# Sparse-attention encoder step: value products with high and low values side by side, their two parts added on VectorE, the division by the sums on GpSimd

## The chip, the cores and the metric

The kernel runs on one core of one Trainium2 chip. The metric is the device time of one execution in microseconds (us), lower is better. "VectorE" is the engine that the profile calls DVE, "ScalarE" is ACT, "GpSimd" is POOL, "TensorE" is PE (PEld are its weight loads), and SP's queue issues most DMAs.

## What is computed

One layer of an encoder for 1024 prompt rows and 32 sample rows. The part that matters here is the attention: for each query the chosen keys (at most 256, by an indexer) are kept by a mask, and the result is a softmax over them times the values.

```
logits = jnp.einsum('bthd,btkhd->bthk', q, kg).astype(jnp.float32) * (HEAD_DIM ** -0.5)
logits = jnp.where(valid[:, :, None, :], logits, -jnp.inf)
p = jax.nn.softmax(logits, axis=-1)
return jnp.einsum('bthk,btkhd->bthd', p.astype(v.dtype), vg)
...
h = x + jnp.concatenate([attn, sgu], axis=-1) @ w_out
```

There are 8 heads of 64 columns. All is float32; the kernel carries a number as two 16-bit parts, a high one and the low rest, and multiplies high by high, high by low and low by high.

## The kernel before

After the projections (up to about 474 us of the span) comes the attention, up to about 662 us, and then the output projection and the feed-forward part, in which TensorE is nearly always busy. The change lies in the attention.

**Jobs.** The attention goes by tiles of 128 queries, in the order of `ATT_TILES`: prompt tiles 0, 1, 2, then the sample rows (`LAST`), then prompt tiles 3 to 7. Prompt tile t sees (t + 1) * 128 keys. A job is one tile and one head (for the sample rows four heads at once), so there are 66: jobs 0 to 7 are tile 0, 8 to 15 tile 1, 16 to 23 tile 2, 24 and 25 the sample rows, 26 to 33 tile 3, and so on to 58 to 65 for tile 7. Each engine runs its own list of the jobs in order; nothing overtakes within an engine.

**One job.** TensorE makes the logits (`qk`, L1046). VectorE adds the mask, takes the maximum (`peak`, L1941). ScalarE takes the exponential and its sum (`exp`, L1531). Then, by groups of up to four blocks of 128 keys: TensorE transposes the weights (`turn`, L1069), ScalarE copies the high part (`pt_cast`, L1542), VectorE makes the low part (`pt_low`, L1952), and two groups later TensorE multiplies by the values (`pv`, L1099). For each block of keys and each head these are three matmuls of 64 columns: high weights by high values, high weights by low values, low weights by high values, all added up in the same 64 columns of PSUM. Four heads, that is half a tile, share a PSUM bank.

**End of half a tile.** When four heads are done, VectorE's `normalise` (L1964) reads the bank, multiplies by the reciprocal sums `rinv` and writes the half to `o32` in SBUF; it stands at the group two after the half's last. There are 18 such halves.

**End of a tile.** Three jobs after a tile's last, ScalarE copies the high part of `o32` (`o_cast`, L1549) and GpSimd makes the low part (`o_low`, L834). Then TensorE transposes both for the output projection (L1066), and VectorE and ScalarE copy them out. `o_cast` stands in ScalarE's list ahead of that job's `pt_cast`.

**What else GpSimd does here.** In jobs 0 to 13 it makes low parts of cached keys and values (`cached_low`, L820); TensorE's `turn_cached` (L1110) and ScalarE's `cached_turned` (L1553) wait for those of the keys. From job 26 it prepares the output weights piece by piece: `out_piece_scale` (L840) two jobs ahead, then ScalarE's high part (`piece_hi`, L438), which waits for the scaling, then `out_piece_low` (L845). The scalings stand at jobs 26, 31, 36, 41, 46, 51, 56 and 61. VectorE, besides, makes the masks of later tiles in jobs 0 to 20 (`mask_step`, L1903 to L1918).

Of the kernel before, what the change touches and what calls it, by code (L numbers as in the profile page):

```python
# [32 lines left out]
ALU = mybir.AluOpType  # L33
# [3 lines left out]
P = 128  # L37
# [9 lines left out]
HD = 64  # L47
# [53 lines left out]
def encoder_step(nc, a):  # L101

    ctx = ExitStack()
    with ctx:
        M = ctx.enter_context(nc.sbuf_tensor("M", [P, 209600 // 4], F32))

        def sem(name):
            return ctx.enter_context(nc.semaphore(name))
# [68 lines left out]
        PTs = [view(RW, 2048 * i, [2, 512], F16) for i in range(3)]  # L177
# [30 lines left out]
        def tiny(n):  # L208
            v = small[:, _n[0]:_n[0] + n]
            _n[0] += n  # L210
            return v
# [17 lines left out]
        rinv = [tiny(HEADS) for _ in range(2)]  # L229
# [6 lines left out]
        def bank(b):  # L236
            return PS[:, b, :]
# [32 lines left out]
        mask_ready = sem("mask_ready")  # L270
        qk_done, logit_max, exp_done = sem("qk_done"), sem("logit_max"), sem("exp_done")
        pt_turned, pt_hi, pt_ready, pv_done = sem("pt_turned"), sem("pt_hi"), sem("pt_ready"), sem("pv_done")
        rs_inv, o_ready = sem("rs_inv"), sem("o_ready")
        o_hi, o_lo = sem("o_hi"), sem("o_lo")
        o_scaled = sem("o_scaled")
        q_packed = sem("q_packed")
# [172 lines left out]
        def heads(v, n=HEADS):  # L449
            return v.rearrange("p (h d) -> p h d", h=n)  # L450
# [35 lines left out]
        NJ = len(JOBS)  # L486
# [5 lines left out]
        def half_of(j):  # L492
            return 2 * ATT_TILES.index(JOBS[j][0]) + JOBS[j][1] // 4
# [17 lines left out]
        TILE_AT = {t: ATT_TILES.index(t) for t in range(NT)}  # L511


        groups, g_first = [], []
# [9 lines left out]
        NG = len(groups)  # L524
# [7 lines left out]
        def o_bank(j):  # L532
            return 6 + JOBS[j][1] // 4
# [9 lines left out]
        def o32_of(i):  # L543
            return o32[ATT_TILES[i] == LAST]

        NORM_AT = {g_first[j + 1] - 1 + PV_LAG: j for j in HALF_END}

        ALL_STORES = [sum(par(cC[n], x) == p for n in ("ki", "k", "v") for x in range(NT)) +
                      (par(cC["vs"], LAST) == p) for p in range(2)]
# [121 lines left out]
        def _(pool):  # L671
# [154 lines left out]
            for i in range(PACK):  # L826
                for lo, hi in ((0, i * DEC), ((i + 1) * DEC, P)):
                    for h in (range(i, HEADS, PACK) if hi > lo else ()):
                        last = pool.memset(qT[:, LAST, :, h, lo:hi], 0.0)
                        last.then_inc(q_packed, 1)  # L830

            def o_low(i):
                pool.wait_ge(o_hi, i + 1)
                pool.tensor_tensor(ohl[:, 1, :], o32_of(i), ohl[:, 0, :], ALU.subtract).then_inc(o_lo, 1)  # L834
# [7 lines left out]
            def out_piece_low(i):  # L842
# [2 lines left out]
                pool.tensor_tensor(wl[wbuf(c)][:, off:off + ks * width], stage[piece_slot[i]][:, 0:ks * width],  # L845
                                   wh[wbuf(c)][:, off:off + ks * width], ALU.subtract).then_inc(w_split, 1)

            for j in range(NJ):
                if j + 2 < 16:
                    cached_low(j + 2)  # L850
                if j + 2 in OUT_PIECES:
                    out_piece_scale(OUT_PIECES[j + 2])
                if j in OUT_PIECES:
                    out_piece_low(OUT_PIECES[j])
                if j - (MIX_LAG - 1) in TILE_END:
                    o_low(TILE_END.index(j - (MIX_LAG - 1)))
            o_low(NT - 1)

            def t_blocks(f, x, n):
# [40 lines left out]
        def _(pe):  # L900
# [172 lines left out]
            def pv(g):  # L1073
                j, b0, nb = groups[g]
                if b0 is None:
                    return
                t, h = JOBS[j]
                if h % 4 == 0 and half_of(j) >= 2:
                    pe.wait_ge(o_ready, half_of(j) - 1)
                parts = ((g, b0, nb),)  # L1080
                if t == LAST:


                    if b0 + nb < S_OF[t] // P:
                        return
                    parts = tuple((x,) + groups[x][1:] for x in range(g_first[j], g + 1))
                if j == PACKS[0]:
                    pe.wait_ge(kc_lo, 16)
                for x, _, _ in parts:
                    wait_low(pe, x)  # L1090
                rows = rows_of(t)
                for hd in (range(h, h + PACK) if t == LAST else (h,)):
                    o = bank(o_bank(j))[0:rows, (hd % 4) * HD:(hd % 4 + 1) * HD]
                    for r, b, i in ((pv_count[x] % 3, b1 + i, i) for x, b1, n in parts for i in range(n)):
                        v = (Vs if t == LAST and b < 8 else V)[:, b, hd]
                        q0 = i * P + (hd - h) * rows
                        end = b == S_OF[t] // P - 1
                        for n, (sp, sv) in enumerate(((0, 0), (0, 1), (1, 0))):
                            last = pe.matmul(o, PTs[r][:, sp, q0:q0 + rows], v[:, sv, :],  # L1099
                                             start=(b == 0 and n == 0), stop=(end and n == 2),  # L1100
                                             skip_group_check=True)
                last.then_inc(pv_done, len(parts))

            pe.wait_ge(evac_done, NC * NT)
# [639 lines left out]
        def _(dve):  # L1744
# [38 lines left out]
            for ti, t in enumerate(SCORE_TILES):  # L1783
                S = S_REAL[t]
                half = S // 2
# [24 lines left out]
            for t in SCORE_TILES[:-1]:  # L1810

                o = SC_OFF[t]
                dve.memset(scores[0:CHUNK, o + S_OF[t] - CHUNK:o + S_OF[t]], INADMISSIBLE)
            o = SC_OFF[LAST - 1]
# [70 lines left out]
            for j in range(ON_DVE, NS):  # L1885
                o, S = SC_OFF[SCORE_TILES[j]], S_REAL[SCORE_TILES[j]]
# [65 lines left out]
                dve.tensor_tensor(r[:, 1, 0:x * P], bank(pt_bank(g))[:, 0:x * P], r[:, 0, 0:x * P],  # L1952
                                  ALU.subtract).then_inc(pt_ready, 1)

            def normalise(j):

                i, half = divmod(half_of(j), 2)
                dve.wait_ge(pv_done, pv_count[g_first[j + 1]])
                dve.wait_ge(rs_inv, j + 1)
                if JOBS[j][0] == LAST:  # L1960
                    dve.wait_ge(kc_turned, 8)
                elif i and half == 0:
                    dve.wait_ge(o_lo, i - (ATT_TILES[i - 1] == LAST))
                dve.tensor_tensor(heads(o32_of(i)[:, half * 256:half * 256 + 256], 4),  # L1964
                                  heads(bank(o_bank(j))[:, 0:256], 4),
                                  rinv[i % 2][:, half * 4:half * 4 + 4].unsqueeze(2).broadcast_to([P, 4, HD]),
                                  ALU.mult).then_inc(o_ready, 1)

            for i in range(EARLY_MASKS):
                for k in range(7):  # L1970
# [4 lines left out]
            for j in range(NJ):  # L1975
                if j < 7 * (NS - EARLY_MASKS):
                    mask_step(EARLY_MASKS + j // 7, j % 7)
                t, h = JOBS[j]
                ri = rinv[TILE_AT[t] % 2]
                if j + 3 < NJ:  # L1980
                    peak(j + 3)
                dve.wait_ge(exp_done, j + 1)
                if t == LAST:

                    S = S_REAL[t]
                    if j == PACKS[0]:
                        dve.memset(ri, 1.0)
                    dve.reciprocal(rpack[j % 2], rs[:, j % 4:j % 4 + 1]).then_inc(rs_inv, 1)
                    dve.wait_ge(rs_inv, j + 1)
                    dve.tensor_scalar(LP[j % 4][:, 0:S], LP[j % 4][:, 0:S], rpack[j % 2], None,  # L1990
                                      ALU.mult).then_inc(p_scaled, 1)
                else:
                    dve.reciprocal(ri[:, h:h + 1], rs[:, j % 4:j % 4 + 1]).then_inc(rs_inv, 1)
                for g in range(g_first[j], g_first[j + 1]):
                    pt_low(g)
                    if g in NORM_AT:
                        normalise(NORM_AT[g])
            normalise(NJ - 1)
            pt_low(NG - 1)


# [235 lines left out]
```

## Time and profile before

| what | value |
|---|---|
| median of 3 runs | 1440.9 us (1438.02 to 1442.58) |
| profiled execution, its own time | 1443.37 us |
| span of the profiled execution | 1441.6 us |
| granted clock of TensorE, mean | 0.951 of 2.4 GHz |
| TensorE busy | 1293.2 us (90%), 10636 matmuls |
| VectorE busy | 816.8 us (57%) |
| ScalarE busy | 717.5 us (50%) |
| GpSimd busy | 498.9 us (35%) |

The shares are means over the whole program; the attention takes some 190 us of it, and there no engine is busy all the time. Times in the rows are counted from the start of the span.

### The profile page before, as it was taken

The numbers are of one execution on the slowest core, as the hardware profiler recorded it, in microseconds if no ns is written. First come the engines' busy times: TensorE is split into PE (matmuls) and PEld (weight loads), VectorE is DVE, ScalarE is ACT, GpSimd is POOL, SyncE is SP. The second block draws the span as 40 slices with busy tenths as digits, with TensorE's granted clock in tenths as the row PEclk, the third lists the DMA queues.
The fourth block names the chain that finished last, engine by engine and source line by source line (L and its number), as shares of the span: only waits on it lengthen the run. The fifth ranks groups of instructions, "written<-read, shape, count | busy, mean of one in ns | idle before, by whom it ended". The sixth has DMA issues, their size and how long they took to land.

```text
span 1441.6 us, 29366 instructions
## 1 busy us (share of the span) xinstructions
PE 1293.2 (90%) x10636; PEld 928.2 (64%) x10636; DVE 816.8 (57%) x1495; ACT 717.5 (50%) x1408; POOL 498.9 (35%) x542
## 2 busy tenths in 40 slices
PE   6868887999996666798997999999999998999997
PEld 3443333544443445565555888888888887888886
DVE  5324675889988565896656555666565552212022
ACT  5455788888784844893434444444444441001011
POOL 5872436367258531443003333333333300000001
PEclk9988999999999579999998999999999999999999
DMA  6121001212100310114231222112222127211013
GB/s 240 45 64 33 15 3 44 59 37 83 66 18 0 88 37 17 45 31 140 88 107 39 60 58 58 47 42 56 58 58 58 29 91 205 65 60 38 0 31 91
DMA packets 81597, 86.70 MB, mean 60 GB/s; under 512 B 6768, under 2 KB 63120, under 8 KB 81520
## 3 DMA queue, kind: packets, MB, share of 16 engines
q1 hardware_dynamic: 76112, 75.07, 18.1%
q10 hardware_dynamic: 4992, 9.51, 1.8%
q0 software_dynamic: 416, 1.08, 0.2%
q8 instruction: 49, 0.80, 0.2%
q14 instruction: 28, 0.23, 0.0%
HBM read 72.34 MB, written 13.31 MB: 59 GB/s over the span
## 4 chain that ended last, share of the span: by engine, by line
PE 55%; DVE 5%; ACT 4%; issue 2%; POOL 1%; DMA 1%; SPq 1%; POOLq 0%; ACTq 0%; DVEq 0%
PE PS L1189 29%; PE PS L1246 15%; PE PS L1152 6%; DVE M L1952 1%; PE PS L1069 1%; PE PS L1046 1%; DVE M L1941 1%; PE PS L1099 1%; ACT M L1542 1%; DMA M<-in_w_down 1%; ACT M L1531 1%; SPq L653 1%; PE PS L1233 1%; PE PS L1166 0%; PE PS L1066 0%
## 5 line engine op out<-in xcount | busy, mean ns | idle before, releaser
L1189 PE MATMUL PS<-M 128*128 128x264 f16 x3696 | 420.8, 278 | 9.6 <-ACT M L1646 9.6
L1189 PEld LDWEIGHTS PS<-M 128*128 128x128 f16 x3696 | 363.2, 98 | 66.6 <-ACT M L1646 10.2
L923 PE MATMUL PS<-M 128*128 128x512 f16 (+1 forms) x1512 | 309.4, 366 | 0.5 <-DVE M L1754 0.4
L1246 PE MATMUL PS<-M 128*128 128x256 f16 x2112 | 233.2, 274 | 6.6 <-DVE M L2166 6.6
L923 PEld LDWEIGHTS PS<-M 128*128 128x128 f16 (+1 forms) x1512 | 139.8, 104 | 153.1 <-issue 13.9
L1246 PEld LDWEIGHTS PS<-M 128*128 (+1 forms) x2112 | 207.2, 98 | 32.2 <-issue 7.5
L1833 DVE TENSOR_SCALAR_CACHE_REDUCE M<-M,small 128x384 f16<-128x384 f32 (+5 forms) x162 | 132.9, 881 | 0.8
L872 POOL TENSOR_TENSOR M<-M 128x264 f32<-128x264 f32 x44 | 34.7, 789 | 283.4 <-ACT M L1646 283.4
L688 POOL TENSOR_TENSOR small<-small 128x1 f32<-128x1 f32 x18 | 3.4, 189 | 317.1 <-ACT M L1738 237.3
L2005 DVE SCALAR_TENSOR_TENSOR M<-M 128x2048 f16<-128x2048 f32 (+1 forms) x44 | 88.9, 2025 | 36.1 <-ACT M L1584 36.1
L2166 DVE SCALAR_TENSOR_TENSOR M<-PS,M 128x256 f32 (+1 forms) x32 | 13.6, 424 | 165.3 <-PE PS L1246 165.3
L1646 ACT ACTIVATE M<-PS 128x264 f32<-128x264 f32 x132 | 51.3, 388 | 100.8 <-PE PS L1189 88.2
L1152 PE MATMUL PS<-M 128*128 128x512 f16 x384 | 84.2, 379 | 0.0
L1669 ACT ACTIVATE M<-M 128x1024 f16<-128x1024 f32 (+1 forms) x24 | 22.7, 978 | 117.1 <-PE PS L1233 82.7
L1464 ACT ACTIVATE M<-M,small 128x1056 f16<-128x1056 f32 x62 | 72.8, 1174 | 11.2 <-DVE small L1845 10.4
L1584 ACT ACTIVATE M<-M 128x2048 f16<-128x2048 f32 (+1 forms) x44 | 74.2, 1688 | 0.0
L1656 ACT ACTIVATE M<-M 128x264 f32 (+1 forms) x88 | 37.2, 423 | 70.2 <-DVE M L2090 36.3
L1069 PE MATMUL PS<-ident,M 128*128 128x128 f32 x306 | 57.0, 298 | 16.8 <-DVE M L1952 10.4
L1952 DVE TENSOR_TENSOR M<-PS,M 128x512 f16<-128x512 f32 (+3 forms) x102 | 53.5, 549 | 28.1 <-ACT M L1542 27.4
L2082 DVE TENSOR_TENSOR M<-PS,M 128x264 f32<-128x264 f32 x44 | 18.9, 432 | 83.7 <-PE PS L1189 82.3
L1152 PEld LDWEIGHTS PS<-M 128*128 128x128 f16 x384 | 37.5, 98 | 43.5
L1046 PE MATMUL PS<-M 128*128 128x512 f16 (+3 forms) x240 | 56.5, 361 | 9.5 <-DVE small L1941 8.1
(178 smaller groups left out, 1947.8 us busy)
## 6 DMA issues: line engine op xcount, KB each, us to landing
M<-in_w_in SPq DMA_DIRECT2D x24, 512.0 KB, 3.7
M<-in_w_gate SPq DMA_DIRECT2D x22, 512.0 KB, 4.0
M<-in_w_up SPq DMA_DIRECT2D x22, 512.0 KB, 5.2
M<-in_w_down SPq DMA_DIRECT2D x20, 512.0 KB, 4.1
M<-in_x_prompt SPq DMA_DIRECT2D x16, 512.0 KB, 5.0
M<-in_w_out SPq DMA_DIRECT2D x8, 512.0 KB, 3.8
h_scratch<-M ACTq DMA_DIRECT2D x8, 512.0 KB, 5.1
M<-h_scratch SPq DMA_DIRECT2D x16, 256.0 KB, 7.7
```

Of the source, the lines that this page charges most:

```text
L923: last = pe.matmul(bank(b)[:, 0:w], xnT[:, ds(t, 1), k, s, :].squeeze(1), wt[wbuf(c)][:, k * w:(k + 1) * w], start=(k == 0 and i == 0), st ...
L1046: last = pe.matmul(PSf[:, l_bank(j) * 512 + c0:l_bank(j) * 512 + c0 + n], qT[:, t, s, hd, :], key[:, hd, c0:c0 + n], start=(s == 0 and hd ...
L1069: last = pe.transpose(bank(pt_bank(g))[:, i * P:(i + 1) * P], LP[j % 4][:, (b0 + i) * P:(b0 + i + 1) * P], ident[:])
L1152: last = pe.matmul(bank(2 * p + d), mixT[:, t, k, s, :], wt[d][:, k * 512:(k + 1) * 512], start=(k == 0 and i == 0), stop=(k == KT - 1 and ...
L1189: last = pe.matmul(o, wsp[x][:, zw, wb, k * P:(k + 1) * P], ablk[:, ab, za, k * HT + s * SC:k * HT + (s + 1) * SC], start=(name not in kep ...
L1246: last = pe.matmul(o[:, 0:256], cols[:, ds(m * SC + r * P, P)], wt[dc % 2][:, f, :], start=(f == 0 and i == 0), stop=(f == FT - 1 and i == 2))
L1464: act.activation(sign_out, scores[:, o:o + TOK], ACT.Sign, scale=-1.0, bias=kth[:, j:j + 1], accum_out=signs[:, i:i + 1]).then_inc(signs_s ...
L1584: act.activation(wsp[x][:, 0, 4 * half:7 if half else 4, :], tb if half else raw[x], ACT.Copy, scale=WS).then_inc(w2_hi, 1)
L1646: act.activation(buf[s], bank(BANKS[x][s]["a"])[:, 0:SC], ACT.Copy).then_inc(kept, 1)
L1833: dve.tensor_scalar(dump[x][:, 0:S], scores[:, o:o + S], kth[:, j:j + 1], None, ALU.is_ge, ALU.add, accum_out=cnt[:, j:j + 1]).then_inc(se ...
L1952: dve.tensor_tensor(r[:, 1, 0:x * P], bank(pt_bank(g))[:, 0:x * P], r[:, 0, 0:x * P], ALU.subtract).then_inc(pt_ready, 1)
L2005: dve.scalar_tensor_tensor(out=wsp[x][:, 1, b, :], in0=tb if half else raw[x], scalar=WS, in1=wsp[x][:, 0, b, :], op0=ALU.mult, op1=ALU.su ...
```

## The change

The two value parts, which lie next to each other in `V`, are now one operand of 128 columns: high weights by both parts in one matmul, then low weights by the high part into the first 64 of these columns. A head takes 128 columns of PSUM, so half a tile takes the whole bank. VectorE adds the two parts of 64 columns with a `tensor_reduce` into `o32`; it doesn't divide. GpSimd multiplies `o32` in place by `rinv`, in its list ahead of the other work of the job in which VectorE adds. `o_cast` still waits for the divided result (`o_ready`); the reuse of the PSUM bank now waits for the addition (`o_summed`).

```
--- before.py
+++ after.py
...
+        NORM_JOB = {groups[g][0]: j for g, j in NORM_AT.items() if g < NG}
...
+            def normalise(j):
+                i, half = divmod(half_of(j), 2)
+                pool.wait_ge(o_summed, half_of(j) + 1)
+                o = heads(o32_of(i)[:, half * 256:half * 256 + 256], 4)
+                pool.tensor_tensor(o, o, rinv[i % 2][:, half * 4:half * 4 + 4].unsqueeze(2).broadcast_to([P, 4, HD]),
+                                   ALU.mult).then_inc(o_ready, 1)
+
             for j in range(NJ):
+                if j in NORM_JOB:
+                    normalise(NORM_JOB[j])
                 if j + 2 < 16:
                     cached_low(j + 2)
                 if j + 2 in OUT_PIECES:
...
+            normalise(NJ - 1)
             o_low(NT - 1)
...
                 if h % 4 == 0 and half_of(j) >= 2:
-                    pe.wait_ge(o_ready, half_of(j) - 1)
+                    pe.wait_ge(o_summed, half_of(j) - 1)
...
-                    o = bank(o_bank(j))[0:rows, (hd % 4) * HD:(hd % 4 + 1) * HD]
+                    o = bank(o_bank(j))[0:rows, (hd % 4) * 2 * HD:(hd % 4 + 1) * 2 * HD]
...
-                        for n, (sp, sv) in enumerate(((0, 0), (0, 1), (1, 0))):
-                            last = pe.matmul(o, PTs[r][:, sp, q0:q0 + rows], v[:, sv, :],
-                                             start=(b == 0 and n == 0), stop=(end and n == 2),
-                                             skip_group_check=True)
+                        pe.matmul(o, PTs[r][:, 0, q0:q0 + rows], v.rearrange("p r d -> p (r d)"),
+                                  start=(b == 0), stop=end, skip_group_check=True)
+                        last = pe.matmul(o[:, 0:HD], PTs[r][:, 1, q0:q0 + rows], v[:, 0, :],
+                                         start=False, stop=end, skip_group_check=True)
...
-            def normalise(j):
+            def add_halves(j):
...
-                dve.tensor_tensor(heads(o32_of(i)[:, half * 256:half * 256 + 256], 4),
-                                  heads(bank(o_bank(j))[:, 0:256], 4),
-                                  rinv[i % 2][:, half * 4:half * 4 + 4].unsqueeze(2).broadcast_to([P, 4, HD]),
-                                  ALU.mult).then_inc(o_ready, 1)
+                both = bank(o_bank(j)).rearrange("p (h r d) -> p h d r", h=4, r=2)
+                dve.tensor_reduce(heads(o32_of(i)[:, half * 256:half * 256 + 256], 4), both,
+                                  mybir.AxisListType.X, ALU.add).then_inc(o_summed, 1)
...
+                if h == 0 and TILE_AT[t] >= 2:
+                    dve.wait_ge(o_ready, 2 * TILE_AT[t] - 2)
```

GpSimd's list during the first two tiles. Before, `cached_low` (L820) runs through, broken only by the two `o_low` (L834):

```order
L820 TENSOR_TENSOR M<-M 128x8x64 [waits kc_hi] x11
L834 TENSOR_TENSOR M<-M 128x512 [waits o_hi]
L820 TENSOR_TENSOR M<-M 128x8x64 [waits kc_hi] x3
L834 TENSOR_TENSOR M<-M 128x512 [waits o_hi]
L840 TENSOR_SCALAR M<-M 128x1024 [waits stage1_loaded]
```

The same place now (the line numbers are one higher, and L853 is the division, which waits for VectorE's addition):

```order
L821 TENSOR_TENSOR M<-M 128x8x64 [waits kc_hi] x5
L853 TENSOR_TENSOR M<-M,small 128x256 [waits o_summed]
L821 TENSOR_TENSOR M<-M 128x8x64 [waits kc_hi] x4
L853 TENSOR_TENSOR M<-M,small 128x256 [waits o_summed]
L821 TENSOR_TENSOR M<-M 128x8x64 [waits kc_hi] x2
L835 TENSOR_TENSOR M<-M 128x512 [waits o_hi]
L821 TENSOR_TENSOR M<-M 128x8x64 [waits kc_hi] x2
L853 TENSOR_TENSOR M<-M,small 128x256 [waits o_summed]
L821 TENSOR_TENSOR M<-M 128x8x64 [waits kc_hi]
L853 TENSOR_TENSOR M<-M,small 128x256 [waits o_summed]
L835 TENSOR_TENSOR M<-M 128x512 [waits o_hi]
```

The sixth of these `cached_low` (that of cached block 7, the last of the keys; two stand earlier) and the tenth (block 11) now stand behind a division, that is behind VectorE's jobs 5 and 9.

GpSimd's list at the output weights, from the first `out_piece_low` (L845) on, before:

```order
L845 TENSOR_TENSOR M<-M 128x1024 [waits w_hi]
L834 TENSOR_TENSOR M<-M 128x512 [waits o_hi]
L840 TENSOR_SCALAR M<-M 128x1024 [waits stage0_loaded]
L845 TENSOR_TENSOR M<-M 128x1024 [waits w_hi]
L840 TENSOR_SCALAR M<-M 128x1024 [waits stage1_loaded]
L834 TENSOR_TENSOR M<-M 128x512 [waits o_hi]
```

And now:

```order
L846 TENSOR_TENSOR M<-M 128x1024 [waits w_hi]
L835 TENSOR_TENSOR M<-M 128x512 [waits o_hi]
L853 TENSOR_TENSOR M<-M,small 128x256 [waits o_summed]
L841 TENSOR_SCALAR M<-M 128x1024 [waits stage0_loaded]
L846 TENSOR_TENSOR M<-M 128x1024 [waits w_hi]
L853 TENSOR_TENSOR M<-M,small 128x256 [waits o_summed]
L841 TENSOR_SCALAR M<-M 128x1024 [waits stage1_loaded]
L835 TENSOR_TENSOR M<-M 128x512 [waits o_hi]
```

The scaling of the second piece (job 31), which waited only for its DMA, now stands behind the division of the half that ended with job 29, which VectorE adds in job 31. The same holds of the scaling at job 46, behind the half that ended with job 45.

## Rows read from the trace of the kernel before

**Rows 1.** Windows of the span: busy us and instructions by engine, clock, DMA.
```profile
474.00:534.00 60.00, 41.55 (x316) 28.29 (x317) 43.50 (x121) 40.38 (x100) 30.40 (x31) 0.60 0.25 75
...
574.00:662.00 88.00, 73.81 (x1046) 56.96 (x1043) 73.53 (x179) 73.87 (x146) 35.97 (x17) 1.00 0.11 32
```

**Rows 2.** Groups by line and shape: count, busy us, mean ns, idle before.
```profile
L1952 DVE TENSOR_TENSOR M<-PS,M 128x512 f16<-128x512 f32 x52 | 35.1, 685 | 23.3 <-ACT M L1542 22.8
L744 POOL TENSOR_TENSOR M<-M 128x256 f32<-128x256 f32 x27 | 21.2, 784 | 0.0
L1964 DVE TENSOR_TENSOR M<-PS,small 128x256 f32<-128x256 f32 x18 | 7.5, 414 | 0.6 <-PE PS L1099 0.6
```

**Rows 3.** Timeline of TensorE at full clock: start, us, line, shape, count.
```profile
587.65 0.61 PE L1066 MATMUL PS<-ident,M 128*128 128x128 f16 x8 [0.93 <-DVE M L1952]
588.09 0.51 PE L1099 MATMUL PS<-M 128*128 128x64 f16 x12
...
589.43 0.25 PE L1099 MATMUL PS<-M 128*128 128x64 f16 x3
```

**Rows 4.** Timeline around VectorE's job 5, first half of tile 0.
```profile
493.11 1.16 POOL L820 TENSOR_TENSOR M<-M 128x512 f16<-128x512 f32 x1 [0.82 <-ACT M L1450]
...
493.76 0.41 DVE L1964 TENSOR_TENSOR M<-PS,small 128x256 f32<-128x256 f32 x1
...
494.10 0.66 DVE L1918 TENSOR_SCALAR M<-M 128x896 f32<-128x896 f32 x1
...
494.33 1.03 PE L1110 MATMUL PS<-ident,M 128*128 128x128 f16 x8
...
496.19 1.02 ACT L1553 ACTIVATE M<-PS 128x1024 f16<-128x1024 f16 x1
```

**Rows 5.** Timeline at the end of tile 0.
```profile
501.08 4.25 POOL L820 TENSOR_TENSOR M<-M 128x512 f16<-128x512 f32 x2 [0.56 <-ACT M L1450]
...
501.98 2.41 DVE L1910 TENSOR_TENSOR_SCAN M<-M 128x1024 f16<-128x1024 f16 x1
...
505.30 2.13 POOL L834 TENSOR_TENSOR M<-M 128x512 f16<-128x512 f32 x1
...
507.49 1.03 PE L1066 MATMUL PS<-ident,M 128*128 128x128 f16 x8 [4.63 <-POOL M L834]
```

**Rows 6.** Timeline at the end of tile 1.
```profile
522.03 1.31 DVE L1912 SCALAR_TENSOR_TENSOR M<-M,small 128x1056 f16<-128x1056 f16 x1
522.14 0.63 ACT L1549 ACTIVATE M<-M 128x512 f16<-128x512 f32 x1 [0.15 <-DVE M L1964]
...
522.68 0.47 ACT L1542 ACTIVATE M<-PS 128x384 f16<-128x384 f32 x1
...
523.81 0.54 DVE L1952 TENSOR_TENSOR M<-PS,M 128x384 f16<-128x384 f32 x1
```

**Rows 7.** Timeline at the second piece of output weights (job 33 of ScalarE).
```profile
569.27 2.77 POOL L840 TENSOR_SCALAR M<-M 128x1024 f32<-128x1024 f32 x1
...
575.43 0.41 DVE L1964 TENSOR_TENSOR M<-PS,small 128x256 f32<-128x256 f32 x1
...
577.45 1.04 ACT L438 ACTIVATE M<-M 128x1024 f16<-128x1024 f32 x1
...
579.00 0.69 DVE L1952 TENSOR_TENSOR M<-PS,M 128x512 f16<-128x512 f32 x1 [0.94 <-ACT M L1542]
```

**Rows 8.** Timeline at the fifth piece (job 48 of ScalarE).
```profile
611.25 0.41 DVE L1964 TENSOR_TENSOR M<-PS,small 128x256 f32<-128x256 f32 x1
...
613.74 1.04 ACT L438 ACTIVATE M<-M 128x1024 f16<-128x1024 f32 x1
```

**Rows 9.** Timeline at the end of the attention.
```profile
662.12 0.42 DVE L1964 TENSOR_TENSOR M<-PS,small 128x256 f32<-128x256 f32 x1 [0.62 <-PE PS L1099]
...
663.28 1.16 POOL L834 TENSOR_TENSOR M<-M 128x512 f16<-128x512 f32 x1 [5.87 <-ACT M L1549]
...
664.72 0.62 PE L1066 MATMUL PS<-ident,M 128*128 128x128 f16 x8
```

More of the change, by code:

```diff
@@ L272, in encoder_step @@
         pt_turned, pt_hi, pt_ready, pv_done = sem("pt_turned"), sem("pt_hi"), sem("pt_ready"), sem("pv_done")
-        rs_inv, o_ready = sem("rs_inv"), sem("o_ready")
+        rs_inv, o_summed, o_ready = sem("rs_inv"), sem("o_summed"), sem("o_ready")
         o_hi, o_lo = sem("o_hi"), sem("o_lo")
@@ L1996, in _ @@
                     if g in NORM_AT:
-                        normalise(NORM_AT[g])
-            normalise(NJ - 1)
+                        add_halves(NORM_AT[g])
+            add_halves(NJ - 1)
             pt_low(NG - 1)
```

## Prediction

> **What bounds the kernel now.** I read the windows by stage first, then the groups by line, then the timeline of all engines at each of the 18 places where half a tile ends. In most of the attention (574 to 662 us) TensorE, VectorE and ScalarE are each busy about 73.5 us of 88, 84%, and GpSimd 36 us [rows 1]. So none of the three is the bound by itself: the path runs from transposes on TensorE to the copy on ScalarE, the low part on VectorE and back. A delay that falls on any step of that ring moves the end, unless the step had waited anyway; only GpSimd has time to spare. Before 534 us TensorE's clock is 0.60 of full on the mean [rows 1] and VectorE has the masks to make besides.
>
> **TensorE: nothing.** At full clock 12 value matmuls take 0.51 us and 3 take 0.25 us [rows 3], so one more costs (0.51 - 0.25) / 9 = 28.9 ns. That is close to the time that 64 columns need at 2.4 GHz, 26.7 ns, so I take it that the columns set the pace and not the weights that come with each. Then the new pair, 128 and 64 columns, costs 3 x 28.9 = 86.7 ns, what the three matmuls cost. There are 360 such pairs in place of 1080 matmuls, and the gain is 0. The other end: eight matmuls of 128 columns, each with weights of its own, take 0.61 us with their tail, at most 76 ns each [rows 3]; a pair would be at most 76 + 29 = 105 ns, 18 ns more, 6.6 us over all pairs if all of them lay on the path. I take 0. The Trainium skill speaks against the change here: "TensorE: Matmul & The Clock Gate", section Back-to-back issue gap, gives about 81 ns for each matmul of 128 columns in a stream of loads and matmuls, in place of some 56 ns alone. By it a pair would take 110 ns, and TensorE 360 x 23 ns = 8.4 us longer; the row of eight is already below it.
>
> **VectorE: 0.27 us more for each half.** The product with the sums read 256 elements from PSUM in 0.41 us [rows 2]. The addition reads 512; no such reduction is in the trace. From below its cost is bounded by the 0.41 us for the same output; from above by the scan over 1024 elements, 2.41 us [rows 5], 1.21 us for 512. The nearest row is an operation with 512 elements from PSUM, 0.685 us [rows 2]. I take 0.68, that is +0.27 (ends: 0 and +0.80).
>
> **GpSimd: 0.78 us for each half, and a place in its list.** The nearest row is a product of 128x256 float32, 0.784 us on the mean [rows 2]. The work itself fits into GpSimd's idle time. What costs is the order: the division waits for VectorE, and all that stands behind it in GpSimd's list now waits too, although before it ran ahead of VectorE. Five places lie on the path.
>
> *a. Job 5.* `cached_low` of block 7 ended at 493.11 + 1.16 = 494.27, and TensorE turned that block at once [rows 4]. Now the order is addition, division, `cached_low`: 493.76 + 0.68 + 0.78 + 1.16 = 496.38, 2.1 us later. ScalarE took the result of TensorE, done at 494.33 + 1.03 = 495.36, only at 496.19 [rows 4], so 0.8 is absorbed and 1.3 remains. VectorE's mask step comes right behind the addition, for 0.66 us [rows 4]. If it shuts GpSimd out, the division starts at 494.10 + 0.27 + 0.66 = 495.03 and 1.9 remains. That VectorE can do so is seen at tile 0, where two `cached_low` that take 1.16 us elsewhere took 4.25 us together while a scan ran [rows 4, 5]. I take 1.6. Behind the late copy stand ScalarE's and then VectorE's next low part, so it is on the ring. By the Trainium skill, "SBUF — State Buffer", section Who interferes with whom, GpSimd and certain VectorE operations take turns at a shared pair of ports, the later one waiting out the whole instruction; with it the term is 1.9, without it 1.3, and the 4.25 us agree.
>
> *b. End of tile 0.* TensorE stood idle 4.63 us for `o_low`, done at 505.30 + 2.13 = 507.43 [rows 5]. Now the scan begins 0.27 later and ends at 501.98 + 0.27 + 2.41 = 504.66. The division waits for it, till 505.44. The two `cached_low` of 1.16 us, of which one was already done ahead of the scan, follow till 507.76, and `o_low` takes 1.16 undisturbed or 2.13 as here: 508.9 to 509.9. That is 1.5 to 2.5 later; I take 2.0.
>
> *c. End of tile 1.* `o_cast` started at 522.14 [rows 6]. The mask step behind the addition now ends at 522.03 + 0.27 + 1.31 = 523.61, the division at 524.39, so `o_cast` is 2.25 late. The `pt_cast` behind it, which ended at 522.68 + 0.47 = 523.15, had 0.66 us to spare before VectorE's low part at 523.81 [rows 6]. That leaves 1.6 (not shut out: 0.27 + 0.78 - 0.66 = 0.4). I take 1.6.
>
> *d. Second piece of output weights.* Its scaling was done from 569.27 on, long before `piece_hi` at 577.45 [rows 7]. Now it stands behind the division of the half that VectorE adds at 575.43, so it ends at 575.43 + 0.68 + 0.78 + 2.77 = 579.66. ScalarE waits 2.2 us, and VectorE, which already stood 0.94 us for the copy behind `piece_hi` [rows 7], gets it that much later: 2.2.
>
> *e. Fifth piece.* The same: 611.25 + 0.68 + 0.78 + 2.77 = 615.48 in place of 613.74 [rows 8]: 1.7. At the other six pieces at least three jobs lie between the division and `piece_hi`, and the wait is covered; without that cover each would cost some 2 us.
>
> **The end of the attention.** `o_low` of the last tile started at 663.28 and ended at 664.44; TensorE reached its transposes at 664.72, without a wait [rows 9]. The new steps add 0.27 + 0.78 and some 0.1 for one more hand-over: it ends at 665.6, and TensorE, which is the bound from there on, waits 0.9.
>
> **The other halves.** Six halves are in the terms above. Of the other twelve I find five ending in front of a wait of VectorE longer than 0.27 us (for TensorE, GpSimd or ScalarE); for the other seven VectorE goes straight on to work that others wait for: 7 x 0.27 = 1.9 (ends: 0, and 12 x 0.80 = 9.6). VectorE's new wait for `o_ready` at a tile's first job asks for divisions of two tiles back, long done: 0.
>
> **The sum.** 1.6 + 2.0 + 1.6 + 2.2 + 1.7 + 0.9 + 1.9 = 11.9 us. From the profiled execution's 1443.4 us that is 1455.3; that execution lay 2.5 above the median of the runs, so I forecast 1440.9 + 11.9 = 1452.8 us.
>
> **Rivals.** *The weights set the pace.* If the 28.9 ns of a value matmul are its weight load and not its 64 columns, one load in three less saves 360 x 28.9 ns = 10.4 us of TensorE. If all of that lies on the path, and the reduction costs no more than the product did (a to e and the end then add 1.0 + 1.2 + 0.1 + 1.9 + 1.5 + 0.6 = 6.3, the other halves 0), the time is 1440.9 + 6.3 - 10.4 = 1436.8. It becomes faster than can be told from no change (0.3%, 4.3 us) only from a saving of 4.3 us above the delays on. For it: the loads are as many as the matmuls. Against it: the 28.9 ns fit the columns, and TensorE is not alone on the path [rows 1]. Chance 0.05.
>
> *The late work is absorbed.* GpSimd is idle 59% of 574 to 662 [rows 1], and an engine that waited may catch up in a later idle stretch of the ring. If a to e vanish, the end and the seven halves leave 0.9 + 1.9 = 2.8: 1443.7. Against it: at each of the five somebody was already waiting for the very step that gets later [rows 5, 7], or took it within 1 us [rows 4, 6]. Chance 0.17.
>
> *The reduction is slow.* At 1.21 us each of the six terms grows by 0.53, 3.2 in all, and the other halves cost 12 x 0.80 = 9.6 in place of 1.9: 1440.9 + 11.9 + 3.2 + 7.7 = 1463.7. For it: the two numbers that it adds lie 64 elements apart. Chance 0.10.
>
> *The 128 columns are slow.* At 105 ns for a pair and all on the path, 1452.8 + 6.6 = 1459.4. For it: every second load is followed by only 64 columns to hide the next one. Against it: TensorE waits in the ring. The skill's 81 ns is this case with 8.4 in place of 6.6: 1461.2. Chance 0.05.
>
> **How the numbers follow.** The forecast has chance 0.63; its own range goes from the low delays (1440.9 + 6.3 = 1447) to half of the slow reduction's growth (1452.8 + 5.4 = 1458). Faster by over 0.3% has the first rival's 0.05, within 0.3% the second's 0.17, slower the rest, 0.78. A range from 1443 to 1462 takes in the second rival at its edge and the fourth, and leaves out the first and the slowest reductions.
>
> **What would show it.** In the profile after: 720 value matmuls, with pairs at some 87 ns; the reduction near 0.68 us; ScalarE's `piece_hi` idle about 2 us for GpSimd's scaling at the second and the fifth piece and nowhere else; TensorE's turning of block 7 about 2 us later after VectorE's job 5; a longer wait than 4.63 us for the first `o_low`; and a wait of about 0.9 us for the last one. VectorE's additions at the twelve other halves should move the end little. I am wrong if the reduction takes over 1 us, if pairs take over 100 ns, or if ScalarE doesn't wait for the scalings.

## The result, and the profile after

The changed kernel takes 1452.4 us (median of 6 runs, 1450.57 to 1454.59), the kernel before 1440.9 (6 runs, 1438.02 to 1442.58). The ratio is 1.0081, 95% interval 1.0068 to 1.0094: 11.5 us slower.

The page of the changed kernel: the span of the profiled execution (1451.27 us by its own time), and busy us, share and instructions by engine.

```profile
span 1449.5 us, 28671 instructions
...
PE 1287.4 (89%) x10276; PEld 926.2 (64%) x10276; DVE 822.5 (57%) x1495; ACT 718.2 (50%) x1408; POOL 509.7 (35%) x560
```

TensorE has 360 matmuls fewer, and in 574 to 662 us VectorE and ScalarE are less busy than before, not more; the windows that answer to [rows 1]:

```profile
474.00:534.00 60.00, 37.38 (x255) 25.82 (x254) 45.34 (x121) 38.09 (x98) 28.30 (x32) 0.59 0.24 71
...
574.00:662.00 88.00, 72.30 (x762) 54.68 (x760) 71.53 (x170) 71.07 (x142) 41.31 (x25) 0.96 0.11 36
```

So there the work of these engines is spread over more time: what was added is waiting. The groups by line and shape, which answer to [rows 2], and the waits in 474 to 675 us (total us, times, longest):

```profile
L853 POOL TENSOR_TENSOR M<-M,small 128x256 f32<-128x256 f32 x18 | 14.3, 792 | 100.8 <-DVE M L1976 100.8
L1976 DVE TENSOR_REDUCE M<-PS 128x256 f32<-128x512 f32 x18 | 12.2, 680 | 0.6 <-PE PS L1111 0.6
```

```profile
POOL M L853 <- DVE M L1976: 100.8, 18, 12.2
PE PS L1077 <- POOL M L835: 12.9, 3, 6.4
ACT M L1560 <- POOL M L853: 7.4, 3, 2.7
PE PS L1121 <- POOL M L821: 5.0, 6, 2.4
ACT M L438 <- POOL M L841: 3.0, 2, 1.8
```

The addition takes 0.680 us, the division 0.792 us on the mean. GpSimd's 100.8 us of waiting cost nothing by themselves. The four rows below it are what others wait for from GpSimd: the tiles' transposes (L1077) for `o_low`, `o_cast` (L1560) for the division, the turning of cached keys (L1121) for `cached_low`, and, twice, `piece_hi` (L438) for the scaling. The transposes and the turning waited before too, for 9.6 and 2.6 us; `piece_hi` didn't wait for GpSimd at all.

The timeline at the places of the prediction's terms, in order of time:

```profile
491.19 0.67 DVE L1976 TENSOR_REDUCE M<-PS 128x256 f32<-128x512 f32 x1
491.94 0.93 POOL L853 TENSOR_TENSOR M<-M,small 128x256 f32<-128x256 f32 x1 [2.23 <-DVE M L1976]
...
494.04 1.03 PE L1121 MATMUL PS<-ident,M 128*128 128x128 f16 x8 [2.37 <-POOL M L821]
...
501.17 2.28 DVE L1921 TENSOR_TENSOR_SCAN M<-M 128x1024 f16<-128x1024 f16 x1
...
501.33 2.52 POOL L853 TENSOR_TENSOR M<-M,small 128x256 f32<-128x256 f32 x1 [1.88 <-DVE M L1976]
503.82 2.26 POOL L821 TENSOR_TENSOR M<-M 128x512 f16<-128x512 f32 x2
506.05 2.13 POOL L835 TENSOR_TENSOR M<-M 128x512 f16<-128x512 f32 x1
...
508.23 1.04 PE L1077 MATMUL PS<-ident,M 128*128 128x128 f16 x8 [6.45 <-POOL M L835]
...
522.71 0.68 DVE L1976 TENSOR_REDUCE M<-PS 128x256 f32<-128x512 f32 x1
...
525.12 0.63 ACT L1560 ACTIVATE M<-M 128x512 f16<-128x512 f32 x1 [2.12 <-POOL M L853]
...
526.16 0.56 DVE L1963 TENSOR_TENSOR M<-PS,M 128x384 f16<-128x384 f32 x1 [0.99 <-ACT M L1553]
...
579.41 0.68 DVE L1976 TENSOR_REDUCE M<-PS 128x256 f32<-128x512 f32 x1
...
580.17 0.61 POOL L853 TENSOR_TENSOR M<-M,small 128x256 f32<-128x256 f32 x1 [6.89 <-DVE M L1976]
580.29 0.22 PE L1109 MATMUL PS<-M 128*128 128x128 f16 x1
...
580.54 0.22 PE L1109 MATMUL PS<-M 128*128 128x128 f16 x1
...
580.75 2.77 POOL L841 TENSOR_SCALAR M<-M 128x1024 f32<-128x1024 f32 x1
...
583.55 1.06 ACT L438 ACTIVATE M<-M 128x1024 f16<-128x1024 f32 x1 [1.76 <-POOL M L841]
...
585.12 0.69 DVE L1963 TENSOR_TENSOR M<-PS,M 128x512 f16<-128x512 f32 x1 [2.82 <-ACT M L1553]
...
622.72 1.06 ACT L438 ACTIVATE M<-M 128x1024 f16<-128x1024 f32 x1 [1.28 <-POOL M L841]
...
673.95 1.16 POOL L835 TENSOR_TENSOR M<-M 128x512 f16<-128x512 f32 x1 [0.74 <-ACT M L1560]
...
675.17 0.62 PE L1077 MATMUL PS<-ident,M 128*128 128x128 f16 x8 [0.67 <-POOL M L835]
```

Read 579 to 585: addition, division, then the scaling of 2.77 us, which now ends at 583.5; `piece_hi` waited 1.76 us for it, and VectorE's low part behind that 2.82 us in place of 0.94 [rows 7]. The first of four pairs of value matmuls there starts at 580.29 and the fourth at 580.54: 83 ns a pair, at a granted clock of 1.00 (the window from 579.41, below). TensorE turned the cached block 0.57 us after the start of VectorE's operation before [rows 4], and 494.04 - 491.19 = 2.85 us after it now.

The clearest ruler is the start of VectorE's operation at each of the 18 halves. From one such start to the next (worked out from the timelines' rows; "half 1" is the first of tile 0) most intervals of different kernels agree within 0.05 us, so each difference has a place. In us, one profiled execution each:

| interval | before | before, again | after | division behind | scaling first | cached first | addition only | replaced | `o_low` first, no change |
|---|---|---|---|---|---|---|---|---|---|
| 1 to 2 (a) | 7.89 | 7.89 | 9.38 | 7.88 | 9.38 | 7.89 | 7.88 | 7.88 | 7.89 |
| 2 to 3 (b) | 11.51 | 11.51 | 13.34 | 11.24 | 13.33 | 11.24 | 11.66 | 11.83 | 10.34 |
| 4 to 5 (c) | 14.25 | 12.55 | 14.95 | 14.98 | 14.94 | 15.01 | 12.68 | 14.74 | 13.15 |
| 5 to 6 | 12.18 | 11.65 | 12.77 | 12.77 | 12.76 | 12.76 | 11.64 | 11.65 | 11.65 |
| 6 to 7 | 8.43 | 10.09 | 10.19 | 10.18 | 10.19 | 10.18 | 10.19 | 10.22 | 10.12 |
| 8 to 9 | 11.29 | 11.31 | 11.30 | 11.30 | 11.30 | 11.30 | 11.30 | 8.29 | 8.29 |
| 9 to 10 (d) | 5.78 | 5.78 | 7.92 | 6.04 | 6.04 | 7.93 | 6.04 | 6.04 | 5.78 |
| 10 to 11 | 10.76 | 10.75 | 11.81 | 10.82 | 10.82 | 11.81 | 10.82 | 10.81 | 10.75 |
| 13 to 14 (e) | 9.39 | 9.39 | 11.05 | 9.66 | 9.66 | 11.05 | 9.65 | 9.65 | 9.40 |
| 1 to 18 | 168.36 | 167.81 | 180.64 | 172.82 | 176.35 | 177.13 | 169.81 | 169.05 | 164.25 |

### The profile page after: what moved, and what is told of

The parts are those of the page before. It is cut to its first block, busy times and chain, and to the rows that moved or that the text cites. A ratio compares the mean times of both kernels' runs of the same rounds, so it can differ in the third digit from the quotient of the medians.

```text
span 1449.5 us, 28671 instructions
## 1 busy us (share of the span) xinstructions
PE 1287.4 (89%) x10276; PEld 926.2 (64%) x10276; DVE 822.5 (57%) x1495; ACT 718.2 (50%) x1408; POOL 509.7 (35%) x560
## 4 chain that ended last, share of the span: by engine, by line
PE 54%; DVE 5%; ACT 4%; POOL 3%; issue 2%; DMA 1%; SPq 1%; POOLq 0%; ACTq 0%; DVEq 0%
PE PS L1200 28%; PE PS L1257 15%; PE PS L1163 6%; DVE M L1963 1%; PE PS L1080 1%; PE PS L1057 1%; DVE M L1952 1%; ACT M L1553 1%; DMA M<-in_w_down 1%; PE PS L1109 1%; ACT M L1542 1%; SPq L654 1%; PE PS L1244 1%; DVE M L1976 1%; POOL M L853 0%
## 5 line engine op out<-in xcount | busy, mean ns | idle before, releaser
L1553 ACT ACTIVATE M<-PS 128x512 f16<-128x512 f32 (+3 forms) x102 | 48.0, 485 | 34.6 <-PE PS L1080 22.4
```

Of the source, the lines that this page charges most:

```text
L1553: act.activation(PTs[pv_count[g] % 3][:, 0, 0:x * P], bank(pt_bank(g))[:, 0:x * P], ACT.Copy).then_inc(pt_hi, 1)
```

## The experiments

Each gain or loss in us below is a run's ratio to the kernel before, which ran beside it, times that kernel's median there (1439.6 to 1441.5 us). The theory is the prediction's: the place of the division in GpSimd's list costs most, the longer VectorE step the rest, and the pairs nothing. The rivals: that the pairs or the weight loads matter, or that GpSimd's slower division itself does.

**The division moved behind the prefetching.** In the changed kernel's GpSimd loop:

```
             for j in range(NJ):
-                if j in NORM_JOB:
-                    normalise(NORM_JOB[j])
                 (cached_low, out_piece_scale, out_piece_low)
+                if j in NORM_JOB:
+                    normalise(NORM_JOB[j])
                 (o_low)
```

> The changed kernel with one thing moved: in each of GpSimd's jobs the division stands behind the low part of the cached block and the scaling and low part of the output weights, and not ahead of them. Theory (the price is mostly the order in GpSimd's list): the late block 7 goes (1.5 us by the two traces), the scalings of the second and fifth piece are early again (2.1 and 1.7), and at the end of tile 0 one of the two cached blocks is ahead of the division (about 1 of 1.8): 1452.4 - 6.3 = 1446 us, and ScalarE's wait of L438 for L841 is gone. Rival (the price is VectorE's longer operation, or TensorE's wider matmuls): 1452 us, since neither is touched.

Measured: 1444.95 us, ratio to before 1.0027 (1.0012 to 1.0041), +3.9 us. Two lines' order, with no work taken away, is worth 11.5 - 3.9 = 7.6 us of the 11.5. Its waits have no row of L438 for L841 any more, and that for the cached keys is 2.6 us over five waits, as in the trace of the kernel before (its row comes first):

```profile
PE PS L1110 <- POOL M L820: 2.6, 5, 1.2
```

```profile
PE PS L1121 <- POOL M L821: 2.6, 5, 1.2
```

This order doesn't help the end of tile 1, where `o_cast` waits for the division itself: against the addition only (below), its trace is 2.3 us longer from half 4 to 5 and 1.1 from 5 to 6, of 3.0 between halves 1 and 18 in all.

**The pairs alone.** The kernel before with the paired matmuls, `normalise` reading the first 64 columns of each head; so it leaves out the product of high weights with low values.

```
-                                  heads(bank(o_bank(j))[:, 0:256], 4),
+                                  heads(bank(o_bank(j)), 4)[:, :, 0:HD],
```

> The kernel before with the value products of the change alone: 128 columns and then 64, and VectorE's product with the sums reads the first 64 columns of each head, in one operation as before. It leaves out the product of high weights with low values. Theory (the columns set the pace, a pair costs what three matmuls cost): 1440.9, within 1.5 us. Rival (weights set the pace): 1431 to 1437 us. Rival (128 columns cost more than they stream, or the lower number of matmuls lowers the clock in the attention): 1443 to 1447 us.

Measured: 1439.29 us, ratio 0.9998 (0.9983 to 1.0013). So 360 loads fewer give nothing back and the pairs cost nothing, within the interval of -2.4 to +1.9 us. With the 83 ns of a pair, about the time of three matmuls of 64 columns, that speaks for the columns and not the loads as what sets the pace.

**The division alone.** The changed kernel with the three narrow matmuls again and, in place of the addition, a copy.

```
-                dve.tensor_reduce(heads(...), both, mybir.AxisListType.X, ALU.add).then_inc(o_summed, 1)
+                dve.tensor_copy(o32_of(i)[:, half * 256:half * 256 + 256],
+                                bank(o_bank(j))[:, 0:256]).then_inc(o_summed, 1)
```

> The kernel before with the division alone moved to GpSimd, at the places of the change: three matmuls of 64 columns as before, VectorE copies the 256 columns from PSUM (at 0.41 us, as long as the product took), GpSimd divides. Theory (the order in GpSimd's list): the five places and the end cost nearly what they do in the change, each some 0.3 us less: 1.2 + 1.5 + 0.4 + 1.9 + 1.4 + 0.7 = 7.1, so 1448 us. Rival (VectorE's longer operation is the price): 1441 us.

Measured: 1448.15 us, ratio 1.0053 (1.0035 to 1.0071), +7.6 us. With VectorE's step at 0.415 us on the mean, as before, the new hand-over to GpSimd alone brings two thirds of the loss, with the same two waits of `piece_hi`:

```profile
ACT M L438 <- POOL M L841: 3.0, 2, 1.8
```

**All on VectorE.** The changed kernel with the division by VectorE, in place, right behind the addition; GpSimd's list as before the change.

```
                 dve.tensor_reduce(...).then_inc(o_summed, 1)
+                dve.wait_ge(o_summed, half_of(j) + 1)
+                o = heads(o32_of(i)[:, half * 256:half * 256 + 256], 4)
+                dve.tensor_tensor(o, o, rinv[i % 2][:, half * 4:half * 4 + 4]...,
+                                  ALU.mult).then_inc(o_ready, 1)
```

> The changed kernel with the division on VectorE too, as an operation of its own right behind the addition, in place in SBUF; GpSimd has the list of the kernel before. VectorE's part of half a tile grows from 0.41 to 0.68 + some 0.5 us. Theory (the order in GpSimd's list is the price, and VectorE's extra time counts at some 12 of 18 halves): 12 x 0.75 = 9 us above the kernel before, 1450 us, without any wait of ScalarE or TensorE that the kernel before did not have. Rival (VectorE's extra time counts at all halves and was the main price of the change): 0.75 x 18 = 13.5 us, 1454 us or more, slower than the changed kernel.

Measured: 1447.87 us, ratio 1.0053 (1.0032 to 1.0074), +7.6 us. That is under the 1450 us expected. The division takes VectorE 0.426 us a half, and most of the intervals from half 9 on are some 0.47 us longer than with the addition only. So VectorE's time costs, 7.6 us in all, and still less than the 11.5 us of the change with the division in GpSimd's list.

**The scaling ahead of the division**, the rest of the list as changed.

```
+                if j + 2 in OUT_PIECES:
+                    out_piece_scale(OUT_PIECES[j + 2])
                 if j in NORM_JOB:
                     normalise(NORM_JOB[j])
```

> The changed kernel with the scaling of an output piece ahead of the division in GpSimd's job, and the cached blocks still behind it. Theory (the scalings of the second and the fifth piece each delay the ring by their whole wait): 1452.4 - 2.1 - 1.7 = 1448.6 us, and ScalarE's L438 no longer waits for the scaling. Rival (ScalarE's late copy is caught up within the next jobs, and the gain of moving all the division's neighbours came from the cached blocks): 1452 us.

Measured: 1447.15 us, ratio 1.0052 (1.0033 to 1.007), +7.5 us: d and e together are worth 11.5 - 7.5 = 4.0 us. In the table 1.88 of it is in interval 9 to 10, 1.39 in 13 to 14, and another 0.99 in 10 to 11, where no term was.

**`cached_low` ahead of the division**, the scaling still behind it.

```
-                if j in NORM_JOB:
-                    normalise(NORM_JOB[j])
                 if j + 2 < 16:
                     cached_low(j + 2)
+                if j in NORM_JOB:
+                    normalise(NORM_JOB[j])
                 (out_piece_scale, out_piece_low, o_low)
```

> The changed kernel with the low part of the cached block ahead of the division in GpSimd's job, and the scaling still behind it. Theory: block 7 is on time (1.5 us), and at the end of tile 0 one cached block less stands between the division and the last low part (about 1 us): 1452.4 - 2.5 = 1449.9 us. Rival (the cached blocks alone explain what moving both gave): 1445 us. Rival (none of it): 1452 us.

Measured: 1448.36 us, ratio 1.0059 (1.0041 to 1.0077), +8.5 us: a and b are worth 3.0 us. The intervals 1 to 2 and 2 to 3 lose 1.49 and 2.10 us, and hardly anything else moves. The two experiments split the first one: 4.0 + 3.0 against 7.6. Each of these differences is uncertain by some 3 us (the scaling first lies within +4.8 and +10.1, the change within +9.8 and +13.5); the traces carry the split better, with 4.3 + 3.5 against 7.8 between halves 1 and 18.

**The addition alone.** The changed kernel without GpSimd's `normalise`, its list as before; VectorE's step hands over at once.

```
-                if j in NORM_JOB:
-                    normalise(NORM_JOB[j])
...
-                                  mybir.AxisListType.X, ALU.add).then_inc(o_summed, 1)
+                                  mybir.AxisListType.X, ALU.add).then_inc(o_ready, 1)
```

> The changed kernel without the division by the sums, which it leaves out: wide value products, VectorE adds the two parts in one operation of 0.68 us and hands over at once; GpSimd has the list of the kernel before. So only VectorE's 0.27 us a half and TensorE's products are left of the change. Theory (0.27 us count at some 8 of 18 halves): 1440.9 + 2.2 = 1443 us. Rival (they count at all 18): 1440.9 + 4.9 = 1445.8 us. Rival (hidden): 1441 us.

Measured: 1441.27 us, ratio 1.0022 (1.0007 to 1.0036), +3.2 us (1.0 to 5.2); the two medians lie only 1.7 us apart (1439.57 for the kernel before), so the times alone don't tell the expected 2.2 from other values in that range. In the trace seven of the 17 intervals are 0.20 to 0.27 us longer than in the kernel before run again, four 0.07 to 0.15, one 0.09 shorter, the rest unchanged, and half 1 to 18 is 2.00 us longer, near the expected 2.2: the reduction costs its 0.27 us only where VectorE is waited for.

**`o_low` at the front of GpSimd's list, in the kernel before.** A wait for `o_low` stood in the trace before any change, so it was tried by itself.

```
             for j in range(NJ):
+                if j - (MIX_LAG - 1) in TILE_END:
+                    o_low(TILE_END.index(j - (MIX_LAG - 1)))
                 (cached_low, out_piece_scale, out_piece_low)
-                if j - (MIX_LAG - 1) in TILE_END:
-                    o_low(TILE_END.index(j - (MIX_LAG - 1)))
```

> The kernel before with one thing moved: in GpSimd's job the low part of a finished tile stands ahead of the cached block, the scaling and the output piece, and not behind them. It asks whether the order in GpSimd's list also costs the kernel before something. Theory (it does, where TensorE waits for that low part): at the end of tile 0 up to one cached block and its stretch, some 1.5 us, and at the end of the sample rows an output piece of 2.1 us that stands ahead, of which some 1.6: 1440.9 - 3.1 = 1437.8 us. Rival (VectorE's masks and the wait for ScalarE end last there anyway): 1441 us.

Measured: 1437.97 us, ratio 0.9985 (0.9971 to 0.9999), -2.2 us (-4.2 to -0.1), barely more than nothing. The wait that it was to shorten, in the kernel before and then here:

```profile
PE PS L1066 <- POOL M L834: 9.6, 3, 4.6
```

```profile
PE PS L1066 <- POOL M L834: 6.0, 3, 2.5
```

Most of its gain lies from half 8 to 9, 11.29 us before and 8.29 here. TensorE's idle time for `o_low` is half as long there, and the granted clock of the interval is 1.00 and not 0.85; first the kernel before, then this one:

```profile
569.36 0.93 PE L1066 MATMUL PS<-ident,M 128*128 128x128 f16 x8 [3.15 <-POOL M L834]
...
564.14:575.43 11.29, 8.14 (x91) 6.48 (x90) 6.69 (x20) 7.87 (x17) 5.97 (x3) 0.85 0.14 48
```

```profile
566.71 0.61 PE L1066 MATMUL PS<-ident,M 128*128 128x128 f16 x8 [1.65 <-POOL M L834]
...
562.99:571.28 8.29, 6.64 (x91) 5.11 (x90) 6.49 (x20) 7.77 (x17) 5.84 (x3) 1.00 0.13 40
```

So 1.5 of the 3.0 us are the shorter wait, and the rest goes with the clock.

**The change with GpSimd's list in the best order**: `o_low` first, the division last.

```
             for j in range(NJ):
-                if j in NORM_JOB:
-                    normalise(NORM_JOB[j])
+                if j - (MIX_LAG - 1) in TILE_END:
+                    o_low(TILE_END.index(j - (MIX_LAG - 1)))
                 (cached_low, out_piece_scale, out_piece_low)
-                if j - (MIX_LAG - 1) in TILE_END:
-                    o_low(TILE_END.index(j - (MIX_LAG - 1)))
+                if j in NORM_JOB:
+                    normalise(NORM_JOB[j])
```

> The changed kernel with GpSimd's list put in the order o_low, cached_low, scaling of the next piece, low parts, division last, so that nothing that the pace depends on stands behind the division. By the theory that the change's cost is the 0.27 us longer VectorE step per half and the place of the division in GpSimd's list, what is left is the +3.2 us of the kernel without the division (the VectorE step alone), about 0.9 us for the division at the end of the last half, and less 2.2 us for o_low at the front as it measured by itself in the kernel before: about +1.9 us, 1441.5 to 1443.5 us beside 1440 to 1441 for the kernel before. Rival (the division itself, wherever it stands, costs GpSimd time that the pace needs): near the 1445 us of the kernel with the division behind the two, or above. Rival (the wide pairs give something back once the list is mended): at or below 1438 us.

Measured: 1440.23 us, ratio 0.9998 (0.9984 to 1.0012), -0.3 us where +1.9 was expected. The time is 1.3 us under the expected stretch and between the rivals; the kernel takes the time of the kernel before. But the mended list also carries the gain of `o_low`: against the kernel before with `o_low` first, the trace is 169.05 - 164.25 = 4.8 us longer between halves 1 and 18. Of these 1.5 and 1.6 lie in 2 to 3 and 4 to 5, where a tile's `o_cast` waits for the division, and the other 1.7 are the longer VectorE step. So the division as such costs something, but not 11.5 us, and no version with the change measured faster than the kernel before with `o_low` first (whose interval overlaps with this one's).

**The kernel before once more**, one execution.

> The kernel before once more, one look. If the extra 1.8 us between the halves of jobs 23 and 24 in the changed kernel's trace came from where a half-clock stretch happened to fall (on the packs' value matmuls there, on the packs' logits in the first trace of the kernel before), another execution of the kernel before may show that interval near 10.1 us as well, with the logits of the packs then faster (24 matmuls in about 4.1 us, not 5.9). If the interval is tied to the wide pairs, it stays at 8.4 us. Time: 1440 to 1443 us.

Measured: 1442.85 us, and the interval from half 6 to 7 is 10.09 us, as in all the other traces (9.98 to 10.52); only the first one of the kernel before had 8.43. In that first trace the first 24 logits of the packed sample rows, and the value matmuls of the first pack, took:

```profile
528.20 5.91 PE L1046 MATMUL PS<-M 128*128 128x512 f16 x24
...
551.30 3.32 PE L1099 MATMUL PS<-M 128*32 128x64 f16 x108
```

and in the second:

```profile
528.29 4.20 PE L1046 MATMUL PS<-M 128*128 128x512 f16 x24
...
549.47 4.69 PE L1099 MATMUL PS<-M 128*32 128x64 f16 x108
```

Half clock lay on part of the logits in the one (granted 0.68 in 528.20 to 534.10, 0.96 in the other's 528.29 to 532.50) and on part of the value matmuls in the other (0.68 in 549.47 to 554.16, 1.00 in the first's 551.30 to 554.60). The 1.76 us that the changed kernel's trace loses in that interval against [rows 1]'s execution are therefore not laid to the change.

## Why the prediction was right

The forecast was 1452.8 us. By its terms, from the differences of the table (after less before) and the rows at each place:

| term | forecast, us | measured, us |
|---|---|---|
| TensorE's pairs | 0 | 0 (the pairs alone: ratio 0.9998) |
| a, job 5 | 1.6 | 1.49 |
| b, end of tile 0 | 2.0 | 1.83 |
| c, end of tile 1 | 1.6 | 1.3 to 1.5 at VectorE's low parts |
| d, second piece | 2.2 | 2.14 |
| e, fifth piece | 1.7 | 1.66 |
| the other halves | 1.9 | 1.1 |
| end of the attention | 0.9 | 0.7 |
| TensorE's clock | none | 2.6 in the attention, against the first trace |

*The sizes of the operations* were right: 0.680 us for the addition (forecast 0.68), 83 ns for a pair (86.7). A pair of 128 and 64 columns with a weight load each takes about what three matmuls of 64 took, 3 x 28.9 ns. The Trainium skill's 81 ns for a matmul of 128 columns ("TensorE: Matmul & The Clock Gate", Back-to-back issue gap) does not hold in this stream: less the 28.9 ns that a narrow one takes in a stream of its own, the wide one takes 54 ns. The division's mean of 0.792 us met the forecast 0.78 by a mix: 0.61 us where it runs alone (580.17), 2.52 us beside VectorE's scan (501.33). "SBUF — State Buffer", section Who interferes with whom, of the Trainium skill, which has GpSimd and certain VectorE operations take turns, agrees with the 2.52.

*The order* was the main cause, as put. The division waits for VectorE 18 times, and where `cached_low` or the scaling stands behind it, these wait too. Moving it behind them returns a to 7.88 us, d to 6.04 and e to 9.66 (the 0.26 left in d and e is the reduction's).

*c* needs care. VectorE's low part comes 526.16 - 522.71 = 3.45 us after the half's operation; before it came 523.81 [rows 6] - 521.70 = 2.11: 1.3 later, and the next two low parts are 1.5 later. The interval itself is only 0.70 longer, as the first trace of before had a half-clock stretch on the logits that follow. Against the second trace it is 2.40 longer. No experiment took out c alone, so its size stays between these values.

*The other halves* were over-forecast by 0.8: not seven of the twelve but five are waited for, with 0.19 to 0.26 us each; the rest gave nothing.

*Not forecast* was what a wait leaves behind. Interval 10 to 11, without a term, is 1.05 us longer. While the ring waits for the scaling, TensorE stands idle for 3.35 us, up to 585.96. The windows show a granted clock of 1.00 (2.4 GHz) up to 587.33 and of 0.57, 0.50, 0.50 and 0.73 in the next four microseconds (0.50 is 1.2 GHz), for a stretch that in the kernel before was at full clock:

```profile
585.96 0.30 PE L1080 MATMUL PS<-ident,M 128*128 128x128 f32 x1 [3.35 <-ACT M L1542]
```

```profile
579.41:587.33 7.92, 4.25 (x47) 2.85 (x43) 5.10 (x15) 5.34 (x13) 5.48 (x3) 1.00 0.01 2
...
587.33:588.33 1.00, 0.97 (x6) 0.93 (x7) 1.00 (x3) 0.18 (x2) 0.24 (x1) 0.57 0.23 31
588.33:589.33 1.00, 1.00 (x13) 0.94 (x11) 0.79 (x4) 0.61 (x2) 1.00 (x2) 0.50 1.02 332
589.33:590.33 1.00, 1.00 (x7) 0.45 (x5) 0.59 (x2) 1.00 (x4) 1.00 (x1) 0.50 0.42 160
590.33:591.33 1.00, 1.00 (x13) 0.99 (x12) 0.79 (x3) 0.70 (x3) 1.00 (x1) 0.73 0.01 2
```

The same interval with the scaling first, where the wait is gone, and with `cached_low` first, where it is not:

```profile
586.38:597.20 10.82, 7.49 (x84) 5.71 (x85) 7.74 (x24) 8.39 (x21) 4.47 (x3) 1.00 0.14 48
```

```profile
586.48:598.29 11.81, 8.94 (x84) 6.92 (x84) 7.93 (x23) 8.39 (x21) 4.48 (x3) 0.86 0.15 44
```

All three kernels with that wait (after, `cached_low` first, the division alone) show 11.81 us at a granted clock of 0.86; the nine others have 10.75 to 11.28 at 1.00. So d cost 2.14 + 1.05, not 2.2. At e TensorE stood idle for 1.91 us, and the clock stayed at 1.00 (619 to 640 us). Of the rest of the clock's 2.6 us, 1.76 is the interval 6 to 7, which is not laid to the change, and -0.2 the two intervals before it together; against the second trace of before those three (4 to 7) lose 3.6 us, of which c is 1.5. There too the clock differs with the change: four kernels of the table (after, division behind, scaling first, cached first) have 12.76 or 12.77 us in interval 5 to 6, all others 11.64 to 12.18. No experiment isolated that.

The sum came out near partly by luck: these errors offset. From the `MEMSET` row of GpSimd near 475 us, from which the two traces are aligned, to TensorE's last transposes (L1077; L1066 before [rows 9]) the changed kernel is 13.0 us longer, 1 more than the 11.9 forecast. It then regains 2.5 us in the rest of the span, at a granted clock of 0.89 in 760 to 790 us against 0.77. Whether these 2.5 belong to one execution or to the change was not settled. Ahead of the `MEMSET` row, where nothing was changed, its trace is another 2.6 us shorter, so that the two profiled executions are only 7.9 us apart; over the twelve traces that row starts anywhere from 472.3 to 478.0. The medians say 11.5.

The rivals: the late work was not absorbed at any of the five places, the reduction was not slow (0.680 us, not 1.21), the pairs were neither faster nor slower. Two slips in the prediction changed nothing here: the first rival's 1436.8 us lies 4.1 us under the kernel before, inside the 4.3 us that it calls no change, though its chance is booked as faster; and that at each of the five places somebody waited, or took the step within 1 us, is shown by its rows for a to d only, not for e, which yet cost 1.66.

## What to carry to other kernels

When an operation with a wait is put into an engine's list, price what stands behind it there, not its own duration: here an operation of 0.79 us on an engine that is mostly idle cost 7.6 us by standing ahead of prefetching whose own inputs were there, and behind it, against the addition only, 0.7 us by the ratios and 3.0 in the traces. Fewer matmuls and loads were worth nothing here, where the columns stayed the same. And compare traces piece by piece, with a second trace of the unchanged kernel beside them, before a local difference is laid to the change.

## What was not expected of the hardware

ScalarE's wait of 1.76 us for the second piece cost 2.14 + 1.05 = 3.2 us: TensorE had been idle for 3.35 us behind it, and some 1.5 us after work had resumed the granted clock fell to half for some 3 us (587.3 to 591 in the trace after). The same loss followed in all three kernels with that wait, and 3.15 us of idle TensorE in the kernel before went with a loss of the same kind from half 8 to 9. Why the clock falls is not shown: 1.91 us idle at e were not followed by half clock, 2.07 us up to 548.29 in the second trace of the kernel before were. And executions of one and the same kernel differ in where a half-clock stretch lies: the intervals 4 to 5, 5 to 6 and 6 to 7 differ by 1.70, 0.53 and 1.66 us between two executions of the kernel before, though their sum differs by only 0.57.
